# Bias factors and layer 1's first rows moved across the stage boundaries of a two-layer denoising step

## The diff under test

- The bias factors are loaded and exponentiated in stage A's second pass, after the convolution, one head every third step, through one buffer in the place of KV32. They are kept in WAR (as ETI and ETE), and the stage's convolution steps are placed closer (three of four steps instead of two of three).
- Keys, values, queries and gates of the attention move from WAR to buffers of their own in the place of W0B; their loads wait for the last projection matmul instead of the last convolution step, and gates are loaded apart from queries. TensorE enters stage B when its PSUM banks are free instead of when VectorE has ended stage A.
- W0B's four loads are spread over the first pass, one behind each of four supertiles, instead of all at about 48 us.
- In stage B the loads of layer 1's modulation weights are issued at its beginning, the first four modulation steps come within the prompt tiles, and layer 1's weight loads (W1L) come four tiles sooner.
- Layer 1's first four row tiles are read back from tile 20 on (YL), into WAR, normalised once the last bias product is done, and transposed and modulated between the last output projections, with PSUM of the scores and a buffer of their own (H1A). The sum of squares and rsqrt of the last rows move behind stage C's first projections.

```diff
@@ -61,6 +61,10 @@
     def frees(self, sig, *group):
         self.free[self.at.get(group, 0)] = (sig.handle, sig.base + sig.n + 1)
+    def left(self):
+        return [self.free[k] for k in range(self.n - len(self.tiles), self.n) if k in self.free]
     def vacant(self):
         return self.free.get(self.n - len(self.tiles), None)
...
@@ -142,11 +146,14 @@
                         break
                     if ln[0][0] == "LR" and w <= first_qm:
                         break
-                    if ln[0][0] == "LW" and n == 3:
+                    if ln[0][0] == "LW" and n == 2:
                         break
                     lts += ln[0][0] == "LT"
                     n += 1
                     out.append(ln.pop(0))
+            if i >= 4 and g == NGRP and w > first_qm and (w - first_qm) % 3 == 1 and et < 8:
+                out.append(("ET", et))
+                et += 1
             if i >= 4 and w % 4 == 1 and m < 8:
                 out.append(("M", m))
                 m += 1
@@ -158,6 +165,9 @@
     while m < 8:
         out.append(("M", m))
         m += 1
+    while et < 8:
+        out.append(("ET", et))
+        et += 1
     out += ln
     return out
@@ -268,24 +278,20 @@
 def order_b():
-    ets = [[("ET", h)] for h in range(8)] + [[("XR", 0), ("XR", 1)]]
     mods = sum([[[("MB", m)], []] for m in range(len(MODS1))], [])
     w1 = [[("W1L", k)] for k in range(8)]
     cw = [[("CW", k, n)] for k in range(8) for n in range(2)]
-    out = spread(att_steps(0, 8), [[]] * 4 + ets + out_steps(0, 3))
-    out += spread(att_steps(8, 12), after_tiles(out_steps(3, 10), mods[:14], 1))
-    out += spread(att_steps(12, 16), after_tiles(out_steps(10, 14), mods[14:], 2))
+    out = spread(att_steps(0, 8), [[("XR", 0), ("XR", 1)]] + [[]] * 9 + out_steps(0, 3) + mods[:8])
+    out += spread(att_steps(8, 12), after_tiles(out_steps(3, 10), mods[8:], 1) + mods[22:])
+    out += spread(att_steps(12, 16), after_tiles(out_steps(10, 14), w1, 1))
     out += [("RS",)]
-    out += spread(att_steps(16, 20), after_tiles(out_steps(14, 18), w1, 1))
+    out += spread(att_steps(16, 20), out_steps(14, 18)) + [("YL",)]
     out += spread(att_steps(20, 24), after_tiles(out_steps(18, 22), cw, 2))
     out += spread(att_steps(24, 25), out_steps(22, 23))
-    out += [("T2", 24)]
-    last = out_steps(23, 25)
-    out += last[0] + last[1] + [("CL",)]
-    for st in last[2:-1]:
-        out += st
-    out += [("CX", 0, jj) for jj in range(4)]
-    return out + last[-1] + [("FQ", 24)]
+    a, b, c, d = out_steps(23, 25)
+    ct = [("CT", 0, p) for p in range(4)]
+    out += [("CX", 0, jj) for jj in range(4)] + a + b + [("T2", 24)] + ct[0:2] + c + ct[2:] + d + [("CL",)]
+    return out
 SUPC = [(0, [0, 1, 2, 3]), (0, [4, 5, 6, 7])] + [(1, list(range(a, a + 4))) for a in range(0, 16, 4)] + [(1, [16])]
@@ -307,7 +313,7 @@
         return [("CD", s, cc) for cc in range(c0, c1)]
     last = NSUP - 1
-    out = trans(0)
+    out = []
     for s in range(NSUP):
         nx = norm(s + 1) if s < last else []
         for jj in range(4):
...
@@ -411,14 +417,12 @@
     RST = sb(es, "RST", [33])
-    WAR = sb(es, "WAR", [12352], BF16)
+    WAR = sb(es, "WAR", [13312], BF16)
     W0A = WAR[:, 0:12288].rearrange("p (k n) -> p k n", k=8)
     TP = [WAR[:, i * 1920:(i + 1) * 1920] for i in range(5)]
     CBR = WAR[:, 9600:10624].bitcast(F32)
-    KW = WAR[:, 0:4096].rearrange("p (j c t) -> p j c t", j=8, c=4)
-    VW = WAR[:, 4096:8256].rearrange("p (j h d) -> p j h d", j=8, h=8)
-    QT = WAR[:, 8256:10304].rearrange("p (j c t) -> p j c t", j=4, c=4)
-    SGB = WAR[:, 10304:12352].rearrange("p (j c t) -> p j c t", j=4, c=4)
+    ETE = WAR[:, 0:8192].rearrange("p (h a b) -> p h a b", h=8, a=8)
+    ETI = WAR[:, 8192:13312].rearrange("p (h a b) -> p h a b", h=8, a=5)
     REG = sb(es, "REG", [33 * 512], BF16)
...
@@ -657,12 +671,22 @@
                 if g + 5 < NGRP:
                     sp.wait_ge(*cv_mm.of(g))
                     conv_weights(sp, g + 5)
-        sp.wait_ge(*cv_done.of(NGRP - 1))
+            elif lab[0] == "ET":
+                h = lab[1]
+                if h == 0:
+                    for st in store_kv:
+                        sp.wait_ge(*st.total())
+                else:
+                    sp.wait_ge(*et_done.of(h - 1))
+                sp.dma_start(out=EB, in_=ebias[:, h * 1664:(h + 1) * 1664]).then_inc(*eb_in.landed(h))
+        sp.wait_ge(*mm_a.of(*last_a2(A2[-1])))
         def load_queries(n):
             sp.dma_start(out=QT[:, n % 4, :, :], in_=sQ[:, n, :, :]).then_inc(*qg_in[n % 4].landed(n, "q"))
-            sp.dma_start(out=SGB[:, n % 4, :, :], in_=sGB[:, n, :, :]).then_inc(*qg_in[n % 4].landed(n, "g"))
+        def load_gates(n):
+            sp.dma_start(out=SGB[:, n % 4, :, :], in_=sGB[:, n, :, :]).then_inc(*gb_in[n % 4].landed(n))
         def load_keys(j):
             sp.dma_start(out=KW[:, j % 8, :, :], in_=sK[:, j, :, :]).then_inc(*kv_in[j % 8].landed(j, "k"))
@@ -679,6 +703,9 @@
             load_queries(n)
         for j in range(4, 8):
             load_keys(j)
+        sp.wait_ge(*phase_a_dve.of("end"))
+        for n in range(4):
+            load_gates(n)
         for st in store_qk + store_v + store_gb:
             sp.wait_ge(*st.total())
         for lab in ORDB:
@@ -686,8 +713,9 @@
                 n = lab[1]
                 if 4 <= n < NT:
                     sp.wait_ge(*av_mm.of(n - 4, 3))
+                    load_queries(n)
                     sp.wait_ge(*za_done.of(n - 4))
-                    load_queries(n)
+                    load_gates(n)
             elif lab[0] == "KL":
                 sp.wait_ge(*av_mm.of(last_query(lab[1] - 8), 3))
                 load_keys(lab[1])
@@ -701,11 +729,12 @@
                 if n >= 1:
                     sp.wait_ge(*xr_in.of(n - 1))
                 sp.dma_start(out=XR[n % 2][:], in_=src).then_inc(*xr_in.landed(n))
-            elif lab[0] == "CL":
-                sp.wait_ge(*av_mm.of(NT - 1, 3))
+            elif lab[0] == "YL":
+                sp.wait_ge(*pt_mul.of(9, 3))
                 for jj in range(4):
                     y0_load(sp, 0, jj)
+        sp.wait_ge(*av_mm.of(NT - 1, 3))
         for jj in range(4):
             y0_load(sp, 1, jj)
         for lab in ORDC:
@@ -740,15 +769,20 @@
         for b in range(4):
             r = UPR + b * PITCH + 256
             pool.dma_start(out=sU[r:r + 54, :], in_=ZERO[0:54, :]).then_inc(*zu_out.landed("z", b))
-        pool.wait_ge(*mod0_mm.of("mod0"))
-        for g in range(4):
-            pool.dma_start(out=W0B[:, :, g * 512:(g + 1) * 512], in_=w0v[:, :, 1536 + g * 512:2048 + g * 512]).then_inc(*w0b_in.landed(g))
         pool.wait_ge(*cwh_done.of("CWH"))
         pool.dma_start(out=sW, in_=CWB).then_inc(*cw_out.landed("CW"))
-        mod_load(0)
-        mod_load(1)
         for lab in ORDA:
-            if lab[0] == "M":
+            if lab[0] == "U" and lab[2] == 0 and 1 <= lab[1] <= 4:
+                s = lab[1]
+                g = (3, 2, 0, 1)[s - 1]
+                if s == 1:
+                    pool.wait_ge(*mod0_mm.of("mod0"))
+                pool.wait_ge(*u_done.of(gt_a(s, 0)))
+                pool.dma_start(out=W0B[:, :, g * 512:(g + 1) * 512], in_=w0v[:, :, 1536 + g * 512:2048 + g * 512]).then_inc(*w0b_in.landed(g))
+                if s == 4:
+                    mod_load(0)
+                    mod_load(1)
+            elif lab[0] == "M":
                 if lab[1] + 2 < 8:
                     pool.wait_ge(*m_mm.of(lab[1]))
                     mod_load(lab[1] + 2)
...
@@ -785,8 +819,6 @@
         pool.wait_ge(*phase_a_dve.of("end"))
         pool.drain().then_inc(*phase_a.up("end"))
-        for h in range(2):
-            pool.dma_start(out=EB[h][:], in_=ebias[:, h * 1664:(h + 1) * 1664]).then_inc(*eb_in[h].landed(h))
         pool.dma_start(out=WO0[:], in_=w_out_0.rearrange("(k p) n -> p k n", p=128)).then_inc(*wo0_in.landed("WO0"))
         pool.dma_start(out=CK[:], in_=ckT.rearrange("(c p) k -> p c k", p=128)).then_inc(*ck_in.landed("CK"))
         pool.wait_ge(*cvo_done.of("CV"))
...
@@ -813,23 +847,17 @@
                 else:
                     pool.dma_start(out=W1G[:, k:k + 2, :], in_=w1v[:, k:k + 2, :]).then_inc(*w1_in.landed(k))
                 continue
-            if lab == ("ET", 7):
-                for m in range(3):
-                    mod1_load(m)
-            elif lab[0] == "MB":
+            if lab[0] == "MB":
                 if lab[1] + 3 < len(MODS1):
                     pool.wait_ge(*m_mm.of("B", lab[1]))
                     mod1_load(lab[1] + 3)
-            elif lab[0] == "ET" and lab[1] + 2 < 8:
-                h = lab[1]
-                pool.wait_ge(*et_done.of(h))
-                pool.dma_start(out=EB[h % 2][:], in_=ebias[:, (h + 2) * 1664:(h + 3) * 1664]).then_inc(*eb_in[h % 2].landed(h + 2))
             elif lab[0] == "FIN":
                 n = lab[1]
                 pool.wait_ge(*y0_done.of(n))
```

(119 more changed lines are left out.)

102 lines of the change are left out of this document (38 added, 64 removed).

## The computation

```python
def even_output(y_conv, ga, y_att, gb, w_out):
    z = concatenate([y_conv * silu(ga), y_att.reshape(...) * silu(gb)], axis=-1)
    return z @ w_out

# layer 0, for the prompt rows (context_attention) and the sample rows (neighbourhood_attention)
h, gate = ada_modulate(y, c, norm_g, w_ada, b_ada)      # rms_norm(y) * (1 + scale) + shift
a, b, ga, q, k, v, gb = even_projections(h, w_in, qn, kn)  # h @ w_in; q and k RMS-normed per head
y = y + gate * even_output(conformer_conv(a, b, ...), ga, attention(q, k, v, ...), gb, w_out)

# neighbourhood attention, one softmax over window and context keys
s_win = einsum('bjqhd,bkjwhd->bhjqkw', q_r, kw) * ATT_SCALE
s_win = where(col_ok, s_win + bias, -inf)               # bias: learned, by relative row and column
s_ctx = einsum('bjqhd,bmhd->bhjqm', q_r, k_ctx) * ATT_SCALE
p = softmax(concatenate([s_win, s_ctx], axis=-1))
o = p_win @ vw + p_ctx @ v_ctx

# layer 1
h, gate = ada_modulate(y, c, norm_g, w_ada, b_ada)
u, g = split(h @ w_in, 2, axis=-1)
y = y + gate * ((multiscale_pool(u, pool_w, pool_scale) * silu(g)) @ w_out)
```

## Baseline

| | us |
|---|---|
| median of 3 runs | 1175.65 |
| the three runs | 1175.5, 1175.65, 1233.19 |
| profiled execution, its time | 1186.37 |
| its span on the slowest core (core 2) | 1184.1 |
| spans of the 8 cores | 1161.7 to 1184.1 |

### Its profile

One profiled execution on the slowest core, in us unless ns is written; L12 is line 12 of the kernel. 1 busy time (PEld: TensorE's weight loads), 2 busy tenths in 40 slices (PEclk: granted clock), 3 DMA queues, 4 the chain that ended last, 5 costly groups with the idle time before them and its releaser, 6 DMA issues.

```text
span 1184.1 us, 22364 instructions; the slowest of 8 cores (1161.7 to 1184.1 us)
## 1 busy us (share of the span) xinstructions
PE 967.1 (82%) x8048; PEld 516.1 (44%) x8048; DVE 519.6 (44%) x910; ACT 556.0 (47%) x863; POOL 103.6 (9%) x163
## 2 busy tenths in 40 slices
PE   0289999899999678760489899889729999999997
PEld 0234444455555244330245555545414445454453
DVE  2034344233547864430156555546601254353547
ACT  2145665553544357470556767768434314223120
POOL 4100000001011010020111100100100000000001
PEclk9999999999999889875589999989959999999999
DMA  9999941899894383139979965983492030312203
GB/s 202 177 175 222 217 150 56 199 278 268 227 243 130 54 196 82 37 108 193 217 212 196 203 138 129 203 184 101 122 223 98 1 135 26 125 73 72 89 19 125
DMA packets 97832, 174.78 MB, mean 148 GB/s; under 512 B 19448, under 2 KB 65672, under 8 KB 96320
## 3 DMA queue, kind: packets, MB, share of 16 engines
q0 software_dynamic: 56384, 81.92, 33.2%
q1 hardware_dynamic: 41344, 91.45, 27.5%
HBM read 152.04 MB, written 52.46 MB: 173 GB/s over the span
## 4 chain that ended last, share of the span: by engine, by line
PE 60%; DMA 17%; ACT 8%; DVE 7%; issue 6%; another core or an unknown queue 1%; POOL 1%; SPq 0%; ACTq 0%; DVEq 0%; POOLq 0%
PE psd L961 10%; PE psd L970 9%; PE psd L1118 7%; PE psd L1148 7%; PE psb L1070 7%; PE psd L1107 5%; PE psd L1024 4%; DMA XY<-ebias 4%; DMA W0B<-w_ada 4%; PE psd L1043 3%; DMA sU<-REG 3%; ACT PT L1302 2%; DMA WAR<-sY 2%; PE psb L907 2%; DVE BNS L1489 2%
## 5 line engine op out<-in xcount | busy, mean ns | idle before, releaser
L1302 ACT ACTIVATE PT<-psd 128x768 bf16<-128x768 f32 (+1 forms) x236 | 168.9, 775 | 73.5 <-PE psd L1024 72.4
L961 PE MATMUL psd<-HT,W0B 128*128 128x512 bf16 (+2 forms) x672 | 151.9, 375 | 13.5 <-DVE QKT L1459 10.0
L1024 PE MATMUL psd<-WAR 64*128 64x128 bf16 x792 | 55.6, 233 | 67.8 <-ACT PT L1302 55.8
L970 PE MATMUL psd<-WAR,HT 128*128 128x512 bf16 x400 | 89.5, 385 | 12.5 <-DMA WAR<-w_in 12.0
L961 PEld LDWEIGHTS psd<-HT,W0B 128*128 128x128 bf16 x672 | 62.3, 101 | 83.9 <-issue 28.1
L1107 PE MATMUL psd<-REG,ZGA 128*128 128x512 bf16 x400 | 91.1, 390 | 2.8 <-DVE ZGA L1601 2.8
L1118 PE MATMUL psd<-ZGA,REG 128*128 128x512 bf16 x384 | 89.4, 378 | 0.0
L1551 DVE TENSOR_TENSOR PT<-PT,ET 128x1280 bf16<-128x1280 bf16 (+1 forms) x68 | 55.0, 808 | 54.4 <-ACT PT L1302 54.2
L1459 DVE SCALAR_TENSOR_TENSOR QKT<-psd,PRM,TMP 128x512 bf16<-128x512 f32 (+2 forms) x56 | 39.9, 712 | 87.2 <-ACT TMP L1254 87.1
L1243 ACT ACTIVATE SQ<-psd 128x512 bf16<-128x512 f32 (+2 forms) x56 | 31.5, 563 | 80.3 <-PE psd L961 77.2
L1024 PEld LDWEIGHTS psd<-WAR 64*128 64x128 bf16 x792 | 26.1, 97 | 96.1 <-issue 91.9
(11 more groups left out here) (154 smaller groups left out, 1551.2 us busy)
## 6 DMA issues: line engine op xcount, KB each, us to landing
WAR<-sW SPq DMA_DIRECT2D x34, 480.0 KB, 8.7
sY<-XY POOLq DMA_DIRECT2D x25, 512.0 KB, 5.5
REG<-xs SPq DMA_DIRECT2D x19, 512.0 KB, 8.3
XY<-xs SPq DMA_DIRECT2D x17, 512.0 KB, 6.3
YR<-sY SPq DMA_DIRECT2D x16, 512.0 KB, 6.6
XY<-ebias POOLq DMA_DIRECT2D x8, 832.0 KB, 7.7
REG<-w_ada POOLq DMA_DIRECT2D x12, 512.0 KB, 9.5
ys<-YR POOLq DMA_DIRECT2D x12, 512.0 KB, 2.9
```

Source lines behind the costliest of these rows:

```text
L961: mm = pe.matmul(ps[:, :N], lhsT=w[:, k, col:col + 128], rhs=hT[:, k, :N], start=(k == 0), stop=(k == 7))
L970: mm = pe.matmul(ps[:, :], lhsT=hT[:, k, jj * 128:(jj + 1) * 128], rhs=w[:, k, col:col + 512], start=(k == 0), stop=(k == 7))
L1024: mm = pe.matmul(ps[:, hh, i * 128:(i + 1) * 128], lhsT=CK[pr, c, key * 128:(key + 1) * 128] if ctx else KW[pr, key % 8, c, :], rhs=QT[pr, ...
L1302: act.activation(out=pt[:, :, 3 * gi:3 * gi + k, :].rearrange("p h a b -> p h (a b)"), in_=bank_s.tile(*lab)[:, :, :k * 128], func=AF.Exp) ...
```

## On the chip

The edit saved 1.3% of the run time.

The changed kernel takes 1164.05 us (median of four runs) beside 1180.18 us of the kernel before (its three runs and one more). One run of each, 1225.74 and 1233.19 us, was a slow one, as some executions of any kernel are, and stays out of the ratio. The ratio is 0.9873, with a 95% interval of 0.9828 to 0.9918: a little faster, 1.3% where 3.7% was forecast. The profiled execution took 1160.36 us, its slowest core spans 1158.5 us, and TensorE is busy for 967.0 us, as before (967.1).

A forecast was written before the change was run, and what follows sets the result against it. TensorE was taken to bound the kernel over the whole span, but to stand idle for transfers where the change acts. The sum 26 + 20 + 3 - 5 = 44 us gave 1132 us, 1108 to 1156 eight times in ten.

The forecast's parts named there:

- 3 us won and 5 us lost: Stage A: W0B's spreading and earlier entry into B give about 3 us; exponentials and their loads cost about 5.
- Bias work: Stage A, between the QK-norm steps: eight exponentials, now two instructions each, and their loads cost about 5 us.
- the single buffer of the bias loads: Stage A's projections: ScalarE's waits for single-buffered bias loads could bring the first stall back elsewhere; no separate size.
- The first stall: Prompt tiles at the attention's start: bias exponentials and 6.7 MB leave; of 52 us, 20 come back, clock included.
- the modulation weights: Attention's start: modulation loads and four modulation steps are pulled into the critical stretch; counted within the 20 us, not separately.
- The second stall: End of stage B: 29.8 us before layer 1's first projection nearly all goes, 3.7 us of transposes stay; about 26 gained.
- strongest way to the other side: Bias-load waits in projections and modulation loads before the first sample tile leave some 20 us: 1157 us; within 2%: 0.09.

## Review

### Why the prediction was wrong: two terms were mis-sized, and one had no place in the sum

The prediction was 1132 us: 26 us won where layer 1 begins, 20 us won where the attention begins, and in the projections ahead of it (stage A) 3 us won and 5 us lost. The kernel took 1164.05 us, 1.3% less than before (ratio 0.9873, 0.9828 to 0.9918). Distances below are medians over the cores of the profiled executions, if no core is named.

**The main cause: stage A became 15 to 20 us longer, where 2 us were forecast.** The first score matmul of the attention comes at 536.3 us instead of 516.6; in the profile of a kernel with the same stage A, in which only layer 1's modulation and its weight loads were put back, it came at 531.5. With the bias factors' work left out of the second projection pass and with the old pacing of the convolution and LayerNorm steps it came at 511.5 us, and the kernel took 1134.6 us (ratio 0.973, 0.9684 to 0.9777). So these two are the whole loss. In what follows a supertile is four row tiles, the unit in which the pass goes.

- *Bias work, 9 to 13 us, where 5 were forecast.* Each head's two exponentials take 0.72 + 1.04 us on ScalarE, in order, between the squares, logarithms and exponentials of the QK-norm (the normalisation of queries and keys). TensorE's next projections wait for VectorE, and VectorE for ScalarE. Before the change ScalarE was busy for 28.95 of the last supertile's 49.0 us on core 4, which looks like room. But in a chain that goes TensorE, ScalarE, TensorE, ScalarE, VectorE, what stands on ScalarE at the wrong moment is paid almost in full: with the old pacing kept and the work left out, with nothing in its place, the last three supertiles took 141.9 instead of 154.8 us, 12.9 us for some 14 us of work. With GpSimd filling the factors instead, and the new pacing, they took 45.3, 46.9 and 47.5 us instead of 47.1, 52.9 and 51.2, 11.5 us less; on one chip, that kernel's first score came 9.0 us sooner than with the same stage A and the bias work. It was not the single buffer of the bias loads, which the forecast had feared: ScalarE waited for a bias load once on either of two cores (0.8 and 0.9 us) and not at all on the other six.
- *Pacing, 7 to 8 us, where nothing was forecast.* The change sets three convolution steps in four slots instead of two in three. The prediction's sum has no term for it. It moves work into the key-out steps of two prompt supertiles, one step for each row tile, in which the keys are normalised and written out and whose chain runs through VectorE twice. In the first of the two, VectorE gets to a convolution result too late: TensorE waits 2.16 us for it, the granted clock falls on most cores (to 0.52 over the next 3.4 us on core 4), and the supertile that follows has lost 4.8 us before its first value projection. In the second, the LayerNorm statistics, which now begin four slots earlier, stand between the steps. A step takes 4.64 us instead of 2.88, or 3.46 with a convolution addition in it, as the kernel with bias work and new pacing both undone shows (core 4; the statistics would stand behind L1526):

```profile
363.30 0.69 DVE L1526 TENSOR_TENSOR KV<-KV,PRM 128x512 f32<-128x512 f32 x1
...
366.18 0.69 DVE L1526 TENSOR_TENSOR KV<-KV,PRM 128x512 f32<-128x512 f32 x1
366.79 0.67 DVE L1535 TENSOR_TENSOR REG<-psb,WAR 128x495 bf16<-128x495 f32 x1
...
369.64 0.69 DVE L1526 TENSOR_TENSOR KV<-KV,PRM 128x512 f32<-128x512 f32 x1
```

The four steps to the supertile's end take 16.79 instead of 12.67 us, 4.1 more. Together that supertile went from 49.8 to 59.6 us. With the old pacing alone put back it took 49.8 again, the supertile behind it 3.4 us more, and the kernel 1147.9 us (ratio 0.9817, 0.9792 to 0.9843); on one chip, the first score came 6.9 us sooner.

**The first stall, where the attention begins: 12.4 us won, where 20 were forecast.** The mechanism was right (TensorE will wait for other transfers), the size was not. From the first score to the first sample tile it takes 73.1 us instead of 82.1, and the rest of the attention stage (stage B) is 3.4 us shorter. Before, the wait of 28.75 us was put down to a bias load, but that load stood in GpSimd's queue behind the output weight and the context keys and values: on the slowest core they were issued from 524.58 us on and landed at 549.26 to 558.41, the bias load behind them at 561.95, while the two issued ahead of them took 4.64 and 7.50 us. The change takes away the bias loads and leaves what stood before them. Now TensorE waits for queries (11.84 us on core 4), the output weight (3.89) and a buffer of results (13.54), while 184 to 215 GB/s move, about what moved before. The mis-sized part is the modulation weights, which the forecast had named and counted in its 20: three loads ahead of the prompt tiles' stores in GpSimd's queue, and one more as each of the early steps is done. With the modulation back in its old place, and layer 1's weight loads with it, the first sample tile came after 55.9 us, with 10.4 us given back later: 6 to 7 us net. That kernel's attention stage was 17 to 19 us shorter than the one before the change, close to the 20. In both cases TensorE still waits for queries, or for queries and the output weight; whether another order of those loads would do better was not tried.

**The second stall, where layer 1 begins: right.** 26.8 us were won where 26 were forecast, and by the forecast's mechanism: the first projection of layer 1 follows the last output projection without a gap. Stage C is 2.7 us longer, which was not forecast. There, the sums of squares and the rsqrt of the last rows with a table load (1.28 us) now stand ahead of the second group's modulation, and TensorE waits longer for it. These are the waits on the slowest cores, before and after:

```profile
915.60 1.05 PE L1092 MATMUL psb<-IDB,WAR 128*128 128x128 bf16 x16 [1.28 <-ACT ZGA L1327]
```

```profile
888.54 1.86 PE L895 MATMUL psb<-IDB,WAR 128*128 128x128 bf16 x16 [4.57 <-ACT ZGA L1195]
```

That this is the 2.7 us is read from the trace and was not tested.

Together: 26.8 + 12.4 - 19.7 - 2.7 = 16.8 us, against 17.3 between the median spans. The forecast's strongest way to the other side ended at 1157 us, near what came. Half of its mechanism came true (modulation loads ahead of the first sample tile), the other half did not (waits for single-buffered bias loads).

### What to carry to other kernels

Before work is moved into a stretch that looks half idle, ask which chain sets that stretch's pace and whether the work lands inside it: a share of busy time says nothing of that. When a pacing rule changes, list which steps now share a slot, above all where steps of another kind begin; here both the closer convolution steps and the first statistics fell on the key-out chain, where each was paid for. And before the wait for a transfer is booked as gain, look at what was issued ahead of it on the same queue: what the change leaves there must still land, and the small stores behind it wait as the load did.

### What the runs showed of the hardware that was not expected

A fill on GpSimd can hold VectorE up. In the run with the old pacing and GpSimd's fills in place of the bias work, one 128x512 bf16 scaling on VectorE took 4.61 us where the median of its 33 instances was 0.41, while GpSimd made four fills of 0.66 to 0.99 us with a transfer issue between them. Without the fills the four scalings took 1.37 us together instead of 5.57, and the supertile 48.4 instead of 53.7 us (core 4). Each core of both kernels with fills has two scalings of over 2 us (2.2 to 4.6), and no core of the other five kernels has one of over 0.8 us. The Trainium skill says in "GPSIMD Engine Reference", section 8 (Key points), that GpSimd shares its SBUF interfaces with VectorE, with contention for some VectorE instructions. The trace agrees that the two meet, and adds that the wait can be ten times the instruction and last through several of GpSimd's.

A small store behind large loads pays for them. The stores of layer 0's results (512 KB) land after 4.5 us in the median of the changed kernel. But the first of them on the slowest core, issued at 582.81 us, took 19.56 us: on its queue the context keys and values and three modulation loads had been issued from 550.61 us on, the last three landed at 594.03, 598.36 and 601.11 us, and the store at 602.37, right behind them. With those modulation loads issued later, the first two stores landed after 5.31 and 3.76 us (core 4), and TensorE's wait of 13.54 us behind such a store was gone.

A transfer on the chain of waits is not a wait of that length. On the slowest core the chain shows 9.22 us for one bias load in stage A, while ScalarE was idle for only 0.91 us ahead of the exponential that used it; the rest of that time it was at other work.
